# First half block of attention begun inside the gate ahead of it, exponentials one step sooner, and the search dealt anew

### What does this kernel compute?

```python
def dsa_attend(q, qi, wi, q_pos, k, v, ki, k_pos, topk):
    logits = jnp.einsum('bthd,bsd->bths', qi, ki)
    score = jnp.einsum('bths,bth->bts', jax.nn.relu(logits), wi)
    score = jnp.where(causal[None], score, NEG)
    _, sel = lax.top_k(score, topk)
    ...
    s = jnp.einsum('btkgd,btjkd->btkgj', qg, ks) * (HEAD_DIM ** -0.5)
    pr = jax.nn.softmax(s, axis=-1)
    o = jnp.einsum('btkgj,btjkd->btkgd', pr, vs)

def decoder_layer(...):
    hn = rmsnorm(h, g_mix)
    q, k, v, qi, ki, wi, glu = project(hn, pos, w_in, g_ik, b_ik)
    a = attn_fn(q, qi, wi, k, v, ki)
    c, conv_state = causal_dwconv(glu, conv_prev, w_dw, b_dw)
    c = jax.nn.silu(layernorm(c, g_cln, b_cln))
    h = h + jnp.concatenate([a, c], axis=-1) @ w_out
    hn = rmsnorm(h, g_ffn)
    u, ffn_state = causal_dwconv(hn @ w_up, ffn_prev, w_fc, b_fc)
    h = h + (jax.nn.silu(u[..., :D_FF]) * u[..., D_FF:]) @ w_down
    gate = jax.nn.sigmoid(rmsnorm(h, g_ple) @ w_ple_gate)
    h = h + (p @ w_ple) * gate
    return h, ...
# then the final rmsnorm of h
```

### What was edited?

The second and third tile (1 and 2) run the scores and masks of their first two head pairs, and two exponentials of the first, inside the gate of the tile ahead. That takes `PROD`, the gate's product, out of the memory in which the probabilities lie, to one buffer instead of two for the prompt. The final norm of the tile ahead moves behind the first transposes of attention. `steps` places exponentials one step of two chunks earlier. The rooms of the plan change: nothing for the last four gate slots ahead of tiles 1 and 2, three index steps instead of four in the up slots ahead of tiles 1 and 2, a start 15 us in arrears for tile 1, and other rooms for the last tile's value slots.

```diff
+SELECT_NS = 15000
+LEFTOVER = (13300, 13300, 13300, 7500, 16000, 0, 0, 0)
+FIRST_SCORES = (4, 5)
+EARLY_TILES = (1, 2)
...
@@ steps
-        exps += [(min(last + 2 + m, (nk - 1) // 2), 2 * jj + x, m) for m in range(2)]
+        exps += [(min(last + 1 + m, (nk - 1) // 2), 2 * jj + x, m) for m in range(2)]
@@ slots
-        out += [("gate", g - 1, 0, k) for k in range(KT_D)]
+        for k in range(KT_D):
+            out.append(("gate", g - 1, 0, k))
+            if g in EARLY_TILES and k == FIRST_SCORES[0]:
+                out.append(("due", mine[0].b, 0, 0))
+            if g in EARLY_TILES and k in FIRST_SCORES:
+                out.append(("score", mine[0].b, FIRST_SCORES.index(k), 0))
...
-    for n in range(-1, 8):
+    for n in range(0 if g in EARLY_TILES else -1, 8):
@@ room
     if kind == "up":
-        return 4700, 4
+        return 4700, 4 if g == 3 else 3
...
     if kind == "gate":
-        return 5700, 4
+        return (0, 0) if g in EARLY_TILES and slot[3] >= FIRST_SCORES[0] else (5700, 4)
...
     if kind == "score":
-        return (0, 0) if g == 3 else (5500, 0)
+        return (0, 0) if g == 3 or g in EARLY_TILES and slot[1] == 4 * g and slot[2] < 2 else (5500, 0)
     if kind == "value" and g == 3:
-        return 10500, 0
+        return LEFTOVER[2 * (slot[1] % 4) + slot[2]], 0
@@ make_plan
-        left = 0
+        left = -SELECT_NS if g == 1 else 0
...
-                elif left <= 0 or not more or (step[0] == "index" and not units):
+                elif left <= 0 or not more:
+                    break
+                elif step[0] == "index" and (not units or g in (1, 2) and left < cost(step)):
                     break
@@ buffers
-        PROD = view(AF0, [2, TILE])
+        PROD = view(MORE + 3072, [1, TILE])
@@ TensorE values
                 turn(0)
                 turn(1)
+                if i == 0 and t.g:
+                    final_norm(tiles[t.g - 1])
@@ TensorE attention
-                for j in range(2):
-                    for c in range(blk.nch):
-                        unit(blk, j, c)
+                if t.g not in EARLY_TILES:
+                    for j in range(2):
+                        for c in range(blk.nch):
+                            unit(blk, j, c)
+                if t.g:
+                    pe.wait_ge(gate_done, 8 * t.g - 1)
                 if t.wide:
                     conv_mean(t)
-                if t.g:
-                    final_norm(tiles[t.g - 1])
@@ TensorE gate
                     index_units(("gate", t.g, 0, k))
+                    if t.g + 1 in EARLY_TILES and k in FIRST_SCORES:
+                        first = tiles[t.g + 1].mine[0]
+                        for c in range(first.nch):
+                            unit(first, FIRST_SCORES.index(k), c)
@@ ScalarE values
                     A.copy(PT[:, p % 4, :], PP[k % 2][:, :]).then_inc(t_copied, 1)
+                    if i == 0 and t.g and kc == 1:
+                        final_norm(tiles[t.g - 1])
@@ ScalarE attention
-                for m in range(2):
-                    exp(t.mine[0], 0, m)
-                if t.g:
-                    final_norm(tiles[t.g - 1])
+                if t.g not in EARLY_TILES:
+                    for m in range(2):
+                        exp(t.mine[0], 0, m)
@@ ScalarE gate
                     relus(("gate", t.g, 0, k))
+                    if t.g + 1 in EARLY_TILES and k >= 6:
+                        exp(tiles[t.g + 1].mine[0], 0, k - 6)
@@ VectorE masks
-                if i == 0 and blk.g:
-                    ve.wait_ge(gate_done, 8 * blk.g)
@@ VectorE attention
-                masks(units, 0)
+                if t.g not in EARLY_TILES:
+                    masks(units, 0)
                 if t.wide:
                     conv_centre(t)
-                if t.g:
+                if t.wide:
                     final_norm(tiles[t.g - 1])
                 for i in range(8):
                     blk, jj = units[i]
                     invert(blk, jj)
                     if i < 7:
                         masks(units, i + 1)
+                    if i == 0 and t.g in EARLY_TILES:
+                        final_norm(tiles[t.g - 1])
@@ VectorE gate
                         ve.wait_ge(gate_done, 8 * t.g + k - 1)
+                        if not t.wide:
+                            ve.wait_ge(gate_done, 8 * t.g + k)
+                    if k == 0 and t.g == 0:
+                        ve.wait_ge(kv_got, 16 * 2 * DEC_B * N_PAGES)
+                    if k == 0 and t.g == 2:
+                        ve.wait_ge(conv_out, 4 * N_TILES)
...
                     selection(("gate", t.g, 0, k))
+                    if t.g + 1 in EARLY_TILES and k in FIRST_SCORES:
+                        blk, j = tiles[t.g + 1].mine[0], FIRST_SCORES.index(k)
+                        if j == 0:
+                            selection(("due", blk.b, 0, 0))
+                        masked(blk, j)
+                        selection(("score", blk.b, j, 0))
```

More of the change, by code:

```diff
@@ L649, in prod @@
             def prod(self, i):
-                return (PRODw if self.wide else PROD)[:, i, :]
+                return PRODw[:, i, :] if self.wide else PROD[:, 0, :]
             def ple(self, i):
@@ L1790, in exp, with values @@
                     ins.then_inc(e_full, 1)
-            def values(units, i):
+            def values(t, units, i):
                 blk, jj = units[i]
@@ L1822, in attention @@
                 for i in range(8):
-                    values(units, i)
+                    values(t, units, i)
                 if t.g:
```

### Where does the old version spend its time?

One profiled execution on the slowest core, in us unless ns is written; L12 is line 12 of the kernel. 1 busy time (PEld: TensorE's weight loads), 2 busy tenths in 40 slices (PEclk: granted clock), 3 DMA queues, 4 the chain that ended last, 5 costly groups with the idle time before them and its releaser, 6 DMA issues.

```text
span 4169.0 us, 40333 instructions
## 1 busy us (share of the span) xinstructions
PE 3872.6 (93%) x13124; PEld 2027.8 (49%) x13124; DVE 2668.2 (64%) x4919; ACT 1130.9 (27%) x2266; POOL 802.1 (19%) x1089
## 2 busy tenths in 40 slices
PE   8968989999989999999978999899988889999997
PEld 3633344444444444444444444344435447777775
DVE  6985868889754368897785449999788521321213
ACT  1234112212144223122155122212125541220211
POOL 5440005555000000000000009997000000000000
PEclk9979999999999999999999999999999999999998
DMA  4442124455221121122111112111210093112121
GB/s 148 149 116 91 61 67 147 143 152 162 73 84 48 64 71 61 66 81 71 65 57 36 71 61 81 48 68 68 79 56 23 27 259 110 61 61 76 61 89 44
DMA packets 157636, 349.75 MB, mean 84 GB/s; under 512 B 21488, under 2 KB 103920, under 8 KB 135824
## 3 DMA queue, kind: packets, MB, share of 16 engines
q1 hardware_dynamic: 124112, 274.74, 19.9%
q0 software_dynamic: 33344, 72.68, 6.0%
HBM read 334.33 MB, written 55.16 MB: 93 GB/s over the span
## 4 chain that ended last, share of the span: by engine, by line
PE 72%; DVE 19%; ACT 4%; issue 2%; DMA 1%; SPq 0%; DVEq 0%; POOL 0%; ACTq 0%; POOLq 0%
PE ps L1044 31%; PE ps L1042 16%; PE ps L1057 11%; DVE t_t L2207 7%; PE ps L1219 3%; PE ps L1259 3%; PE ps L1104 2%; PE ps L1273 2%; DVE arena L2475 1%; DVE arena L2330 1%; DVE threshold_tried L2211 1%; PE ps L1410 1%; ACT arena L1787 1%; DVE arena L2264 1%; ACT arena L1663 1%
## 5 line engine op out<-in xcount | busy, mean ns | idle before, releaser
L1044 PE MATMUL ps<-arena,weight_ring 128*128 128x512 f32 x3936 | 1717.0, 597 | 13.4 <-DVE arena L2015 8.9
L1044 PEld LDWEIGHTS ps<-arena,weight_ring 128*128 128x128 f32 x3936 | 749.2, 191 | 971.9 <-issue 959.9
L2207 DVE TENSOR_SCALAR_CACHE_REDUCE t_t<-arena,threshold_tried 128x384 bf16<-128x384 f32 (+13 forms) x448 | 661.8, 1477 | 10.9
L1042 PE MATMUL ps<-arena,weight_ring 128*128 128x288 f32 x2592 | 635.7, 408 | 9.8 <-DVE arena L2015 9.2
L1042 PEld LDWEIGHTS ps<-arena,weight_ring 128*128 128x128 f32 x2592 | 495.1, 191 | 148.1 <-issue 10.8
L1057 PE MATMUL ps<-arena,weight_ring 128*128 128x512 f32 (+1 forms) x1360 | 519.1, 545 | 0.0
L2475 DVE SCALAR_TENSOR_TENSOR arena<-arena,ffn_conv_w 128x512 f32<-128x512 f32 x352 | 281.6, 801 | 338.7 <-ACT ffn_carry L1936 244.5
L1057 PEld LDWEIGHTS ps<-arena,weight_ring 128*128 128x128 f32 x1360 | 250.7, 204 | 263.8 <-issue 262.4
L1920 ACT COPY arena<-ffn_carry 128x2 f32<-128x2 f32 x176 | 33.8, 192 | 1176.8 <-PE ps L1044 816.3
L2446 DVE TENSOR_TENSOR arena<-arena,ps 128x512 f32<-128x512 f32 (+1 forms) x96 | 67.3, 701 | 299.5 <-PE ps L1042 190.7
L984 POOL DMA_DIRECT2D out_y<-arena x3 | 2.7, 894 | 1294.1 <-DVE arena L2015 1133.0
(11 more groups left out here) (234 smaller groups left out, 3668.1 us busy)
## 6 DMA issues: line engine op xcount, KB each, us to landing
weight_ring<-in_w_pairs SPq DMA_DIRECT2D x165, 1024.0 KB, 4.9
weight_ring<-in_w_down SPq DMA_DIRECT2D x64, 704.0 KB, 4.1
gathered_k<-in_k_t POOLq DMA_DIRECT2D x256, 64.0 KB, 2.1
gathered_v<-in_v_t POOLq DMA_DIRECT2D x256, 64.0 KB, 2.1
arena<-gathered_k SPq DMA_DIRECT2D x64, 256.0 KB, 5.4
arena<-gathered_v SPq DMA_DIRECT2D x64, 256.0 KB, 3.4
arena<-in_x_t SPq DMA_DIRECT2D x8, 1024.0 KB, 9.7
gathered_idx<-in_idx_t POOLq DMA_DIRECT2D x256, 32.0 KB, 2.0
```

What stands on the lines that cost most here:

```text
L1042: ins = mm(bank[:, half, :], w, src[:, half, :], start=start, stop=stop)
L1044: ins = mm(bank, w, src, start=start, stop=stop)
L2207: step(W.tensor_scalar(junk, S, TRY[:, :].bitcast(F32), 0.0, ALU.is_ge, ALU.add, accum_out=COUNT[:, :]))
```

### How long did it take before?

| | before |
|---|---|
| median of 3 runs | 4169.27 us (4167.94 to 4171.57) |
| profiled execution | 4170.56 us, span 4169.0 us |
| PE busy | 3872.6 us, 93% |
| DVE busy | 2668.2 us, 64% |
| ACT busy | 1130.9 us, 27% |
| chain that ended last | PE 72%, DVE 19%, ACT 4%, issue 2% |

### What was predicted before the run?

TensorE, busy 93% of the span, was taken to set the end, so only its idle time could be won. The terms 13 + 14 + 7 - 5 gave 29 us less, 4140 us, with a range of 4113 to 4166 us.

### Did it help?

The kernel needs nearly the same time, 0.4% more.

The changed kernel takes 4187.87 us, median of 5 runs (4184.53 to 4191.4), against 4169.27 us: a ratio of 1.004 with a 95% interval of 1.0029 to 1.0051. It is slower by 18.6 us.

A forecast was written before the change was run, and what follows sets the result against it.

The forecast's parts named there:

- the cost set against the change: Work of four gate slots in two tiles, and 15 us in tile 1, dealt to later VectorE slots: 5 us added.
- The way to the other side: Of 61 us of displaced search and taps, 40 us shows as new waits in attention: 4180 us; slower, chance 0.12.
- The first half block early: Openings of attention in tiles 1 and 2: most of TensorE's 7.2 us of waits goes in each, 13 us off.
- Exponentials sooner: Half blocks seven or more chunks deep: about 0.8 us less in some 18 of them, 14 us off.
- Three index steps in a row instead of four: Tiles 1 and 2: fewer relus in a row, a quarter of roughly 28 us of index-logit waits, 7 us off.

### Why was the prediction wrong?

The forecast was 4140 us, 29 us faster; measured was 4187.87 us, 18.6 us slower. The main cause is VectorE's order of work. Starting the half block early pushed convolution taps and the previous tile's final norm behind or between things that TensorE waits for. With four of tile 2's taps put back into the gate the kernel took 4174.6 us; with the final norm also ahead of the first transposes again it took 4159.69 us, 28.2 us less than the change and 0.29% faster than the kernel before. The two edits that left taps and norm alone, the old exponential steps and the old deal of search in the last tile, took off 3.3 and 3.0 us, with intervals that overlap the change's.

The step that failed was the cost set against the change: the search and taps of four gate slots in each of two tiles, and 15 us more in tile 1, were to be dealt to later slots, ahead of masks that TensorE waits for. Engine and work were right, and 5 us were put on it. With the final norm, which the forecast had counted as hidden, the displaced work measured 28. Two things were missed.

- The taps were counted as room, not followed to their reader. Tile 2's convolution has a deadline: TensorE takes its channel mean ahead of the last half block. Nine taps fewer in the gate moved the last two past it, and TensorE waited 10.56 us there. Nine taps at four per slot are more than two slots, the old last tap stood in the sixth half block's slot, and TensorE takes the mean behind the seventh.
- The final norm was forecast to be hidden behind the first transposes. On TensorE it is two pairs of matmuls. On VectorE it is 8.74 us (3.35 + 5.39) in one piece, and in its old place, during the first exponentials and transposes, VectorE had nothing else to do. In its new place it stood, with three taps, ahead of masks that TensorE needed (8.40 us in tile 2) and, with two, ahead of row sums (5.42 us in tile 1). In tile 3, which has no early half block, its sum came late, and TensorE waited 6.28 us for the masks behind it.

The way to the other side was written down with the right mechanism, displaced search and taps as new waits inside attention (4180 us), though without the final norm. It was given as the unlikely case, with 12 in 100 for slower.

The terms of the gain:

- The first half block early, forecast 13 us: most of 7.2 us of waits in each of two openings. In the old kernel the waits of these openings are 7.2 us in tile 1 and 8.9 in tile 2. In the changed kernel they are 3.8 and 6.3, because two of the half block's four exponentials still run behind the gate's last add; that is 6 us, and the norm and the taps took more than that back. With the taps in the gate and the norm first they are 5.4 and 7.9 us (and 1.4 more for masks right behind). The half block's own worth looks larger, 11 us, if that kernel (0.9971 of the kernel before) is set against the one without it (0.9997). But there two taps stand ahead of the first masks, and TensorE waits 6.75 and 6.11 us for these, where the kernel before waited 1.57 and 3.46: by these waits 7.8 of the 11 us make good a loss by the new deal of taps.
- Exponentials sooner, forecast 14 us. Nothing over the whole kernel: with the old steps it took 4184.53 us, 3.3 us less than with the new, and the intervals overlap. In the traces tile 1 gained about 4 us by it and the last tile lost about as much. In the last tile TensorE's wait for exponentials ahead of the transposes went from 9.3 us to none, and its wait for ScalarE's copies from 1.7 to 13.3 us. ScalarE's program runs in order, and an exponential moved ahead of a copy delays the copy while it waits for VectorE's mask: ScalarE's idle time ahead of exponentials, ended by masks, is 172.1 us with the sooner steps and 49.3 with the old.
- Three index steps in a row instead of four, forecast 7 us. The lead by the gate of tile 0 was larger, 16.8 us (14.4 to 19.9 in the profiles of all runs with the change's arrears), but by another cause. The 15 us of arrears, which the forecast had put among the costs, took the first index steps out of the sample tokens' selection, where TensorE had lost 13.80 and 3.13 us. Behind that place the waits for relus are 36.4 us before and after, so three steps instead of four show no gain. A gain larger than forecast, by work put among the costs, is luck. The trace shows the waits gone; the arrears were not run by themselves.

The best run won 12.4 us over the kernel before on its chip, less than its lead of 14.6 us at tile 0's gate. In its trace 5.5 us go between the end of tile 1's attention and the end of block 8's first half. There TensorE waits 3.27 us in tile 1's gate for an add that stands behind the rest of a search, where the old kernel waited 0.68; that was not isolated. And 5.0 us go in tile 3 behind block 12's first half, where the new deal of search meets the sooner exponentials; in the traces the sooner exponentials alone lost 0.9 us there and the new deal alone 1.4, but the medians do not settle it.

### What carries over to other kernels?

When work moves earlier on the engine that sets the end, list what it pushes aside on the other engines and follow each displaced piece to its reader: a piece is harmless only while its reader comes later than its new place. A stretch in which everyone waits is often where another engine does its housekeeping; closing the wait sends the housekeeping somewhere else. And a wait is not won by starting its last link sooner when that link waits for an earlier one: where an engine's program runs in order, as ScalarE's here, the wait comes back under the name of whatever was pushed behind.

### What did the runs show of the hardware?

The late channel mean cost more than the length of the wait. The windows view of the changed kernel around it (busy time per engine, then TensorE's granted clock), first the wait, then the matmuls behind it:

```profile
2249.00:2258.00 9.00, 0.00 (x0) 0.00 (x0) 9.00 (x16) 0.00 (x0) 0.00 (x0) 0.74 0.00 0
2258.80:2262.00 3.20, 3.20 (x4) 1.45 (x5) 0.00 (x0) 0.00 (x0) 0.00 (x0) 0.50 0.00 0
```

The granted clock is 0.50, the lower of its two levels (1.2 GHz), right behind the wait, and the eight matmuls took 6.05 us; without the wait they took 3.70 us at a granted clock of 1.00. That is 2.35 us on top of 10.56. The Trainium skill, page "TensorE: Matmul & The Clock Gate", section "Part 1: The HAM clock gate", says that the array runs at half rate by default and that activity releases it; this trace agrees with its two levels. Over the whole kernel TensorE's busy time grew by 8.9 us with no matmul added.

Two exponentials among the gate's sigmoids cost ScalarE extra loads of its function table, 1.28 us each: 51 loads against 47. They cost no time that shows: in tile 1's opening ScalarE stands idle for 0.34 us behind the second of these exponentials, until VectorE's last add, before it goes on.
